# A decoder step on 8 NeuronCores: the sums of weight quarters of the first feed-forward layer made by adding DMAs instead of by POOL

## The chip, the cores and the metric

The kernel runs on all eight cores of one Trainium2 chip. Every core runs the same program on its own share of the positions; nothing is exchanged between them. The metric is the device time of the slowest core, in microseconds (us).

## What is computed

The reference is one inference step of a two-layer decoder: a diagonal state-space layer, a gated projection, a first feed-forward layer, then a dilated windowed attention with shared keys and values, and a second feed-forward layer. The case is about the first feed-forward layer alone, which is

```python
def sqrelu_mlp(x, w_up, w_down):
    return jnp.square(jax.nn.relu(x @ w_up)) @ w_down
```

with `x` the normed activations, `w_up` of 1024x4096 and `w_down` of 4096x1024, all in float32. The result is added to the residual stream.

## The kernel before

**Precision.** A float32 operand is split into a high and a low part of a faster format. ACT makes the high part (a copy that rounds), DVE the low part (operand minus high part), and PE adds three products: high x high, high x low, low x high. So each piece of weight costs ACT one pass and DVE one pass before PE can use it.

**Seven products instead of eight.** The layer is cut into eight chunks `c` of 512 hidden columns, each with an UP block (from `x` to the hidden values) and a DOWN block (back to the residual stream). In a block the weight is a 2x2 matrix of quarters `a11, a12, a21, a22`, each 128x1024 numbers (512 KB), and the activations are a 2x2 matrix of quarters `b11..b22` (columns are halved, 322 each). A scheme with seven block products is used. Its seven left factors are three plain quarters and four sums of quarters (`S1 = a21+a22`, `S2 = S1-a11`, `S3 = a11-a21`, `S4 = a12-S2`), and its right factors are sums of activation quarters. One of the seven products is called an item below: U0 to U6 in an UP block, D0 to D6 in a DOWN block, 24 matmuls of 322 columns each. There are 15 such blocks (the last DOWN block is done plainly), 105 items, 2520 matmuls.

**Who makes the sums of weights.** SP loads two 1 MB tiles a block (`w_split`, line 1497) into a ring of three places RAW0 to RAW2. POOL forms the four sums with `a_sum` (line 1554), into two buffers S1 and S2 and over a quarter in the ring. ACT's `a_hi` (line 1694) and DVE's `a_lo` (line 2005) then split each quarter or sum, four and three to four items ahead of PE.

**Who makes the sums of activations.** For the UP blocks they are made once, ahead (XT, XBH, XBL). For each DOWN block POOL forms four with `b_sum` (line 1567) from the squared hidden values HR, ACT takes their high part with `b_hi` (line 1757) and DVE the low part with `b_lo` (line 2066), into two buffers BOP that change places from item to item. D1 is the first item whose right factor comes from `b_sum`: it needs `b_sum(c, 0)`, `b_hi(c, 1)` and `b_lo(c, 1)`, and `b_sum(c, 0)` itself needs the hidden quarter that item U5 completes.

**Results.** DVE reads the two PSUM slots of every DOWN item and adds them to the residual stream (`read`, line 2082); in an UP block `take_up` on DVE (line 2062) and ACT makes hidden values (relu and square, lines 1742 and 1744). A DOWN item may start in its PSUM slots only after DVE read the item two places before.

**The order of work.** Each engine runs a list that is written out by hand, in order, with semaphores between the lists. POOL's list for a chunk was: four `a_sum` of UP, three of DOWN, `b_sum` 0, the fourth `a_sum` of DOWN, `b_sum` 1 to 3. POOL's list therefore mixes sums of weights, which are made ahead, with sums of activations, which PE will want within two items.

Of the kernel before, what the change touches and what calls it, by code (L numbers as in the profile page):

```python
# [1183 lines left out]
class Layers:


    def __init__(self, nc, m):
# [164 lines left out]
def layers_phase(nc, m, block, s, a, outs, states_out):  # L1352
# [98 lines left out]
    def weights(c, kind):  # L1451

        n = N_GLU + 4 * c + 2 * kind
        (a11, a12), (a21, a22) = ((s.ring[x % N_RAW][:, 0:1024], s.ring[x % N_RAW][:, 1024:2048]) for x in (n, n + 1))
        s1, s2 = s.s1[:], s.s2[:]
        return (a11, s1, a12, s1, a21, s2, a22) if kind else (a11, s1, s2, a12, a21, s1, a22)
# [63 lines left out]
    def ring_in(i):  # L1520

        r = ring_slot(i)
        before = len([n for n in range(N_TILE0) if n % N_RAW == r]) if r < N_RAW else 0
        return s.w_in[r], 16 * (before + sum(1 for x in range(i + 1) if ring_slot(x) == r))
# [3 lines left out]
    def _(pool):  # L1528
# [8 lines left out]
        def a_sum(c, kind, x):  # L1537

            n, made = N_GLU + 4 * c + 2 * kind, 4 * (2 * c + kind)
            a11, a12, a21, a22 = (s.ring[i % N_RAW][:, lo:lo + 1024] for i in (n, n + 1) for lo in (0, 1024))  # L1540
            if x == 0:
                for i in (n, n + 1):
                    pool.wait_ge(s.w_in[i % N_RAW], 16 * (i // N_RAW + 1))
            else:
                pool.wait_ge(s.a_made, made + x)

            if x < 2 and made:
                before = (c, UP) if kind else (c - 1, DOWN)
# [30 lines left out]
        for c in range(N_CHUNK):  # L1579
            for x in range(4):  # L1580
                a_sum(c, UP, x)
            if c == 0:
                xt(pool, nc.gpsimd.tensor_tensor, 2)
                xt(pool, nc.gpsimd.tensor_tensor, 3)

                for k in (KT - 2, KT - 1):
                    pool.wait_ge(s.squared, k + 1)
                    pool.wait_ge(s.gathered, k - 1)
                    nc.gpsimd.tensor_tensor(s.sqa[:, 0:COLS], s.sqa[:, 0:COLS], s.sq[:], ALU.add).then_inc(s.gathered, 1)
            if c == N_SEVEN:  # L1590
                break
            for x in range(3):
                a_sum(c, DOWN, x)
            b_sum(c, 0)
            a_sum(c, DOWN, 3)
            for x in range(1, 4):
                if c == 0:
# [1413 lines left out]
```

## Time and profile before

| what | value |
|---|---|
| median of 3 runs | 1139.14 us (1138.28 to 1139.3) |
| profiled execution, its own time | 1142.11 us |
| its span on the slowest core (core 3) | 1140.3 us |
| spans of the other cores | 1125.7 to 1137.5 us |
| PE busy on that core | 1015.4 us, 89% of the span |
| DVE / ACT / POOL busy | 820.1 / 486.5 / 377.1 us |
| read from HBM | 114.50 MB |

The profile gives each engine's instructions with start, duration and the idle time before them, and names what ended that idle time. Times in the trace count from the span's start. The layer of this case runs from 274.1 us (first matmul of U0 of chunk 0) to 707.2 us. "RAW", "S", "WH", "WL" are the loaded tiles, the sums, and the high and low parts of weights; "HR", "TMP", "BOP" the hidden quarters, their sums, and their split form.

### The profile page before, as it was taken

To read this page: it belongs to the slowest core of one execution; us is meant where nothing else is said; L and a number is where in the kernel's file an instruction comes from. 1 tells how busy PE (TensorE), PEld (TensorE's weight loads), DVE (VectorE), ACT (ScalarE), POOL (GpSimd) and SP (SyncE) were. 2 spreads that over 40 slices of the span, in tenths; PEclk is the share of its full clock that TensorE was granted. 3 is DMA by queue.
4 is the path that set the end of the run, shared out by engine and by line. 5 is a ranking of instruction groups with operands and counts; after the bars stand their busy time and mean duration, and the time that the engine had idled before them with its cause. 6 is when DMAs were issued, how large, how long until landed. Compare 5 with 4: busy or idle time off the path is not lost.

```text
span 1140.3 us, 20056 instructions; the slowest of 8 cores (1125.7 to 1140.3 us)
## 1 busy us (share of the span) xinstructions
PE 1015.4 (89%) x8312; PEld 976.0 (86%) x8312; DVE 820.1 (72%) x1156; ACT 486.5 (43%) x717; POOL 377.1 (33%) x307
## 2 busy tenths in 40 slices
PE   4682989999789899999898988999989998999996
PEld 3572989999689899889898988999978886999996
DVE  7998832355989879797979697764446655799664
ACT  5460462234433445353544445353112232666552
POOL 6970910022594656463636461241200000000000
PEclk9886999999899999999999999999979998999987
DMA  7007114210213131312222222211982312677620
GB/s 205 1 23 176 41 64 162 75 43 32 74 38 112 37 112 37 111 47 102 74 75 74 75 75 103 106 38 37 306 267 75 112 38 91 258 254 251 254 75 24
DMA packets 19674, 118.47 MB, mean 104 GB/s; under 512 B 3040, under 2 KB 4960, under 8 KB 6528
## 3 DMA queue, kind: packets, MB, share of 16 engines
q1 hardware_dynamic: 17328, 109.62, 28.1%
q0 software_dynamic: 1104, 6.52, 1.7%
q10 hardware_dynamic: 1152, 1.05, 0.6%
q8 instruction: 66, 1.08, 0.4%
q14 instruction: 24, 0.20, 0.1%
HBM read 114.50 MB, written 2.68 MB: 103 GB/s over the span
## 4 chain that ended last, share of the span: by engine, by line
PE 47%; DVE 16%; issue 10%; DMA 5%; POOL 4%; ACT 2%; DVEq 0%; POOLq 0%; ACTq 0%
PE PS L2758 10%; DVE WL L2005 5%; PE PS L2461 5%; PE PS L2464 5%; PE PS L2462 5%; DVE H L2082 4%; PE PS L2759 4%; PE PS L2633 3%; DMA SMASK<-c_smask 3%; POOL S L1554 2%; DVE BOP L2066 2%; PE PS L2675 2%; DMA RAW<-w_split 2%; PE PS L2715 2%; PE PS L2513 1%
## 5 line engine op out<-in xcount | busy, mean ns | idle before, releaser
L2513 PE MATMUL PS<-XBH,WH 128*128 128x322 f32 x448 | 141.8, 316 | 12.8 <-DVE HR L2062 7.5
L2495 PE MATMUL PS<-BOP,WH 128*128 128x322 f32 x392 | 124.9, 319 | 30.9 <-DVE H L2082 24.2
L2514 PE MATMUL PS<-XBL,WH 128*128 128x322 f32 x448 | 140.7, 314 | 0.0
L2515 PE MATMUL PS<-XBH,WL 128*128 128x322 f32 x448 | 140.6, 314 | 0.0
L2497 PE MATMUL PS<-BOP,WL 128*128 128x322 f32 x392 | 123.0, 314 | 0.0
L2496 PE MATMUL PS<-BOP,WH 128*128 128x322 f32 x392 | 122.6, 313 | 0.0
L2495 PEld LDWEIGHTS PS<-BOP,WH 128*128 128x128 f32 x392 | 75.0, 191 | 37.1 <-issue 37.1
L2513 PEld LDWEIGHTS PS<-XBH,WH 128*128 128x128 f32 x448 | 86.0, 192 | 15.0 <-DVE WL L2005 8.4
L2005 DVE TENSOR_TENSOR WL<-RAW,WH 128x1024 fp32r<-128x1024 f32 x60 | 91.1, 1524 | 3.3 <-ACT WH L1694 3.3
L1694 ACT ACTIVATE WH<-RAW 128x1024 fp32r<-128x1024 f32 x60 | 62.9, 1049 | 55.6 <-PE PS L2497 34.2
L2514 PEld LDWEIGHTS PS<-XBL,WH 128*128 128x128 f32 x448 | 86.3, 193 | 0.0
L2515 PEld LDWEIGHTS PS<-XBH,WL 128*128 128x128 f32 x448 | 85.9, 192 | 0.0
L2461 PE MATMUL PS<-XH,WH 128*128 128x322 f32 x272 | 82.5, 311 | 0.7 <-PEq L2808 0.7
L2462 PE MATMUL PS<-XL,WH 128*128 128x322 f32 x272 | 82.7, 311 | 0.0
L1554 POOL TENSOR_TENSOR S<-RAW 128x1024 f32<-128x1024 f32 x15 | 39.5, 2633 | 124.9 <-DMA RAW<-w_split 122.2
L2758 PE MATMUL PS<-HIDX,PIECE 128*128 128x328 f32 x256 | 75.3, 380 | 0.0
L2496 PEld LDWEIGHTS PS<-BOP,WH 128*128 128x128 f32 x392 | 75.3, 192 | 0.0
L2497 PEld LDWEIGHTS PS<-BOP,WL 128*128 128x128 f32 x392 | 75.0, 191 | 0.0
L2005 DVE TENSOR_TENSOR WL<-S,WH 128x1024 fp32r<-128x1024 f32 x45 | 65.9, 1465 | 8.7 <-ACT WH L1694 8.7
L2758 PE MATMUL PS<-XMX,PIECE 128*128 128x328 f32 x256 | 67.9, 351 | 1.2 <-DVE XMX L2351 1.2
L2066 DVE TENSOR_TENSOR BOP<-HR,BOP 128x644 fp32r<-128x644 f32 x28 | 47.9, 1712 | 23.9 <-ACT BOP L1757 23.5
L2759 PE MATMUL PS<-HIDX,PIECE 128*128 128x164 f32 x256 | 64.3, 251 | 0.0
(434 smaller groups left out, 2831.7 us busy)
## 6 DMA issues: line engine op xcount, KB each, us to landing
RAW<-w_split SPq DMA_DIRECT2D x46, 1024.0 KB, 4.8
RAW<-w_whole SPq DMA_DIRECT2D x26, 1024.0 KB, 6.1
RING<-w_whole SPq DMA_DIRECT2D x22, 1024.0 KB, 5.3
U<-x_turned SPq DMA_DIRECT2D x4, 1040.0 KB, 13.6
H<-x_cols SPq DMA_DIRECT2D x1, 2576.0 KB, 10.8
MASK<-c_mask POOLq DMA_DIRECT2D x1, 1728.0 KB, 13.1
KC<-cache_k POOLq DMA_DIRECT2D x1, 1152.0 KB, 20.3
VCACHE<-cache_v POOLq DMA_DIRECT2D x1, 1152.0 KB, 26.9
```

The source lines that it names most:

```text
L2005: tt(quarter(s.wl, i), weights(c, kind)[p], f32(quarter(s.wh, i)), ALU.subtract).then_inc(s.w_lo, 1)
L2066: tt(s.bop[:, p % 2, 1], hidden()[p], f32(s.bop[:, p % 2, 0]), ALU.subtract).then_inc(s.b_lo, 1)
L2461: mm(out, wh, xh[:, k, c], start=(k == 0), stop=False)
L2462: mm(out, wh, xl[:, k, c], start=False, stop=False)
L2495: mm(out, wh[:, at], bh[:, k], start=(k == 0 and p not in ONTO[DOWN]), stop=False, skip_group_check=True)
L2496: mm(out, wh[:, at], bl[:, k], start=False, stop=False, skip_group_check=True)
L2497: ins = mm(out, wl[:, at], bh[:, k], start=False, stop=(k == 1), skip_group_check=True)
L2513: mm(out, wh[:, at], bh[:, k], start=(k == 0 and p not in ONTO[UP]), stop=False, skip_group_check=True)
L2514: mm(out, wh[:, at], bl[:, k], start=False, stop=False, skip_group_check=True)
L2515: ins = mm(out, wl[:, at], bh[:, k], start=False, stop=(k == KT // 2 - 1), skip_group_check=True)
L2758: mm(z_wide(z), w[:, 0, k % KT], x[:, k].rearrange("p a n -> p (a n)"), start=(k == first), stop=False)
L2759: ins = mm(z_wide(z)[:, QC:], w[:, 1, k % KT], xh[:, k], start=False, stop=(k == last))
```

## The change

The seven left factors of a block each get a place of their own. There are eight places of 512 KB (PART0 to PART7: the six halves of the ring and the two sum buffers), and item `i` uses place `i % 8`. SP loads one quarter into the place of every item (table `PLAIN`), so 105 loads of 512 KB stand where 30 loads of 1 MB stood. For the four sums of a block POOL then issues a DMA that adds a second operand onto the place (table `ONTO_SUM`): two of the four read a quarter from HBM, two read another item's finished sum in its place. To make every step an addition the signs of the scheme are changed: sums of activations turn into differences the other way round or the reverse, DVE's reads of four of the seven DOWN items subtract instead of add, and two of the relu take scale -1. These edits keep the number and shape of DVE's and ACT's instructions. An adding DMA waits for the plain load of its place, for the sum that it reads, and for the adding DMA before it of the same number. A place is loaded again when DVE has split the item in it and the sums that read it have landed.

```diff
+N_ITEM = 14 * N_SEVEN + 7
+N_PLACE = 8
+A11, A12, A21, A22 = range(4)
+PLAIN = ((A11, A21, A11, A12, A11, A12, A22), (A11, A21, A12, A12, A11, A11, A22))
+ONTO_SUM = ({1: A22, 2: ("sum", 1), 4: A21, 5: ("sum", 2)}, {1: A22, 4: A21, 5: ("sum", 1), 3: ("sum", 5)})
...
+        for i in range(N_ITEM):
+            if i >= N_PLACE:
+                item_free(i - N_PLACE)
+            elif i >= 2:
+                sp.wait_ge(s.w_lo, w_.raw_free((5, 6, 7)[i // 2 - 1]))
+            sp.dma_start(s.place[i % N_PLACE][:], part(i, PLAIN[i // 7 % 2][i % 7])).then_inc(s.part_in[i % N_PLACE], 16)
...
-        def a_sum(c, kind, x):
...
-            out, u, v, op = ((s1, a21, a22, ALU.add), (s2, s1, a11, ALU.subtract), (a21, a11, a21, ALU.subtract), (s1, a12, s2, ALU.subtract))[x]
-            nc.gpsimd.tensor_tensor(out, u, v, op).then_inc(s.a_made, 1)
+        def add_part(c, kind, p):
+
+            i = item(c, kind, p)
+            onto = ONTO_SUM[kind][p]
+            if isinstance(onto, tuple):
+                x = item(c, kind, onto[1])
+                summed(pool, x)
+                src = s.place[x % N_PLACE][:]
             else:
-                pool.wait_ge(s.a_made, made + x)
...
+                src = part(i, onto)
+            pool.wait_ge(s.part_in[i % N_PLACE], part_count(i))
+            n, count = sum_of(i)
+            if count > 16:
+                pool.wait_ge(s.sum_in[n], count - 16)
+            pool.dma_start(s.place[i % N_PLACE][:], src, accum_op=ALU.add).then_inc(s.sum_in[n], 16)
...
+        for c in range(N_SEVEN):
+            for p in (1, 4, 5, 3):
+                add_part(c, DOWN, p)
+            for p in (1, 2):
+                add_part(c + 1, UP, p)
             for x in range(4):
-                a_sum(c, UP, x)
...
                 b_sum(c, x)
+                if x >= 2:
+                    add_part(c + 1, UP, x + 2)
```

**POOL, one chunk, the kernel before.** This is POOL's list from the sums of one UP block to the end of the chunk (L1554 is `a_sum`, L1567 `b_sum`; the bracket names the semaphores waited for).

```order
L1554 TENSOR_TENSOR S1_93<-RAW1_57 128x1024 [waits la_w_lo,la_w_in1,la_w_in0]
L1554 TENSOR_TENSOR S2_94<-S1_93,RAW0_56 128x1024 [waits la_w_lo,la_a_made]
L1554 TENSOR_TENSOR RAW1_57<-RAW0_56,RAW1_57 128x1024 [waits la_a_made]
L1567 TENSOR_TENSOR TMP_62<-HR_91 128x644 [waits la_b_lo,la_hid_sq]
L1554 TENSOR_TENSOR S1_93<-RAW0_56,S2_94 128x1024 [waits la_w_lo,la_a_made]
L1567 TENSOR_TENSOR HR_91<-HR_91 128x2x322 [waits la_t_made,la_hid_sq]
L1567 TENSOR_TENSOR TMP_62<-HR_91,TMP_62 128x644 [waits la_t_made,la_hid_sq]
L1567 TENSOR_TENSOR TMP_62<-HR_91,TMP_62 128x644 [waits la_b_lo,la_t_made,la_hid_sq]
```

**POOL, one chunk, the changed kernel.** The same place (L1615 is `add_part`, L1628 `b_sum`; la_w_in0 to 6 and la_part_in7 tell of the plain loads, la_sum_in0 to 3 of landed sums).

```order
L1615 DMA PART4_97<-w_split 128x1024 [waits la_sum_in0,la_w_in0]
L1615 DMA PART7_100<-w_split 128x1024 [waits la_sum_in2,la_part_in7]
L1615 DMA PART0_93<-PART4_97 128x1024 [waits la_sum_in3,la_w_in3,la_sum_in0]
L1615 DMA PART6_99<-PART0_93 128x1024 [waits la_sum_in1,la_w_in1,la_sum_in3]
L1615 DMA PART3_96<-w_split 128x1024 [waits la_sum_in0,la_w_in5]
L1615 DMA PART4_97<-PART3_96 128x1024 [waits la_sum_in1,la_w_in0,la_sum_in0]
L1628 TENSOR_TENSOR TMP_62<-HR_91 128x644 [waits la_b_lo,la_hid_sq]
L1628 TENSOR_TENSOR HR_91<-HR_91 128x2x322 [waits la_t_made,la_hid_sq]
L1628 TENSOR_TENSOR TMP_62<-HR_91,TMP_62 128x644 [waits la_t_made,la_hid_sq]
L1615 DMA PART6_99<-w_split 128x1024 [waits la_sum_in2,la_w_in1]
L1628 TENSOR_TENSOR TMP_62<-TMP_62,HR_91 128x644 [waits la_b_lo,la_t_made,la_hid_sq]
L1615 DMA PART7_100<-PART4_97 128x1024 [waits la_sum_in3,la_part_in7,la_sum_in1]
```

The first four rows are the sums of D1, D4, D5 and D3, the next two those of U1 and U2 of the following chunk. All six now stand in POOL's list ahead of the first `b_sum` of the chunk, and the sixth waits for the fifth to land (la_sum_in0).

**SP, the kernel before and the changed one,** a few rows in the middle of the layer.

```order
L1497 DMA RAW1_57<-w_split 128x2048 [waits la_a_made,la_w_lo]
L1497 DMA RAW2_58<-w_split 128x2048 [waits la_w_lo]
L1497 DMA RAW0_56<-w_split 128x2048 [waits la_a_made,la_w_lo]
L1497 DMA RAW1_57<-w_split 128x2048 [waits la_w_lo]
L1497 DMA RAW2_58<-w_split 128x2048 [waits la_a_made,la_w_lo]
```

```order
L1556 DMA PART0_93<-w_split 128x1024 [waits la_sum_in3,la_w_lo]
L1556 DMA PART1_94<-w_split 128x1024 [waits la_w_lo]
L1556 DMA PART2_95<-w_split 128x1024 [waits la_w_lo]
L1556 DMA PART3_96<-w_split 128x1024 [waits la_w_lo]
L1556 DMA PART4_97<-w_split 128x1024 [waits la_sum_in1,la_w_lo]
L1556 DMA PART5_98<-w_split 128x1024 [waits la_w_lo]
L1556 DMA PART6_99<-w_split 128x1024 [waits la_w_lo]
```

SP's loads no longer wait for POOL's sums (la_a_made) but go one by one behind DVE's splits (la_w_lo), one load per item, eight items after the load of the same place; four in fourteen also wait for the landing of a sum that reads the place.

## Rows read from the trace of the kernel before

**Rows 1.** The page, part 1: busy time of the engines over the span.

```profile
PE 1015.4 (89%) x8312; PEld 976.0 (86%) x8312; DVE 820.1 (72%) x1156; ACT 486.5 (43%) x717; POOL 377.1 (33%) x307
```

**Rows 2.** Windows: chunk 0, chunk 1, chunks 2 to 6, last UP block.

```profile
core 3: us, PE busy (x) PEld busy (x) DVE busy (x) ACT busy (x) POOL busy (x), PEclk, DMA share, GB/s
274.10:350.10 76.00, 58.12 (x343) 55.86 (x341) 68.47 (x46) 33.55 (x38) 54.95 (x19) 0.91 0.16 56
350.10:408.40 58.30, 52.15 (x338) 51.22 (x337) 52.60 (x43) 25.45 (x30) 29.49 (x12) 0.97 0.20 73
408.40:682.20 273.80, 254.11 (x1683) 248.78 (x1682) 229.90 (x201) 126.68 (x150) 148.42 (x60) 1.00 0.22 78
682.20:707.20 25.00, 25.00 (x169) 24.76 (x168) 18.08 (x19) 11.16 (x13) 2.40 (x1) 1.00 0.24 85
```

**Rows 3.** Timeline of PE, chunk 5: first matmuls of D1 and D6.

```profile
602.55 0.39 PE L2495 MATMUL PS<-BOP,WH 128*128 128x322 f32 x1 [0.95 <-issue]
...
623.77 0.39 PE L2495 MATMUL PS<-BOP,WH 128*128 128x322 f32 x1 [2.30 <-DVE H L2082]
```

**Rows 4.** Timeline of POOL in chunk 5: start, duration, line, tiles.

```profile
589.11 2.41 POOL L1554 TENSOR_TENSOR RAW<-RAW,RAW 128x1024 f32<-128x1024 f32 x1
598.07 1.33 POOL L1567 TENSOR_TENSOR TMP<-HR 128x644 f32<-128x644 f32 x1 [6.55 <-ACT HR L1744]
599.36 2.40 POOL L1554 TENSOR_TENSOR S<-RAW,S 128x1024 f32<-128x1024 f32 x1
...
618.96 3.25 POOL L1554 TENSOR_TENSOR RAW<-RAW,RAW 128x1024 f32<-128x1024 f32 x1
```

**Rows 5.** Timeline of DVE in chunk 5.

```profile
590.38 1.83 DVE L2066 TENSOR_TENSOR BOP<-HR,BOP 128x644 fp32r<-128x644 f32 x1 [3.60 <-ACT BOP L1757]
592.13 1.21 DVE L2005 TENSOR_TENSOR WL<-RAW,WH 128x1024 fp32r<-128x1024 f32 x1
...
600.27 2.17 DVE L2066 TENSOR_TENSOR BOP<-TMP,BOP 128x644 fp32r<-128x644 f32 x1 [1.37 <-ACT BOP L1757]
...
612.45 0.82 DVE L2066 TENSOR_TENSOR BOP<-HR,BOP 128x644 fp32r<-128x644 f32 x1
613.19 1.55 DVE L2082 TENSOR_TENSOR H<-H,PS 128x644 f32<-128x644 f32 x2
...
619.88 3.00 DVE L2066 TENSOR_TENSOR BOP<-TMP,BOP 128x644 fp32r<-128x644 f32 x1
```

**Rows 6.** Timeline of ACT in chunk 5: the high part that D1 needs.

```profile
599.49 0.75 ACT L1757 ACTIVATE BOP<-TMP 128x644 fp32r<-128x644 f32 x1 [1.50 <-POOL TMP L1567]
```

**Rows 7.** SP's queue; DMA issues (KB each, us to landing); POOL's timeline of one issue.

```profile
q1 hardware_dynamic: 17328, 109.62, 28.1%
...
ROPE<-c_rope POOLq DMA_DIRECT2D x1, 644.0 KB, 6.7
...
k_dram<-KSB SPq DMA_DIRECT2D x1, 512.0 KB, 3.6
...
709.04 0.58 POOL L1605 DMA_DIRECT2D ROPE<-c_rope  x1 [23.62 <-DVE HR L2062]
```

**Rows 8.** Timeline of PE in chunk 0: first matmuls of U6 and D6.

```profile
309.77 0.60 PE L2513 MATMUL PS<-XBH,WH 128*128 128x322 f32 x1 [5.58 <-DVE HR L2062]
...
346.48 0.39 PE L2495 MATMUL PS<-BOP,WH 128*128 128x322 f32 x1 [2.45 <-DVE H L2082]
```

**Rows 9.** Windows over items U6 and D6 of chunk 0.

```profile
309.70:315.70 6.00, 5.93 (x24) 5.96 (x25) 3.69 (x4) 4.44 (x6) 2.09 (x2) 0.56 0.00 0
346.40:350.10 3.70, 3.62 (x25) 3.66 (x25) 3.70 (x4) 0.00 (x0) 1.44 (x1) 1.00 0.11 44
```

**Rows 10.** Timeline of DVE and POOL in chunk 0, ahead of U6.

```profile
299.15 3.40 DVE L2005 TENSOR_TENSOR WL<-RAW,WH 128x1024 fp32r<-128x1024 f32 x1
302.47 3.65 DVE L2000 TENSOR_TENSOR XBL<-XT,XBH 128x1288 fp32r<-128x1288 f32 x1
301.54 3.22 POOL L1554 TENSOR_TENSOR RAW<-RAW,RAW 128x1024 f32<-128x1024 f32 x1
```

More of the change, by code:

```diff
@@ L1075, with is_sum, sum_of, part_count @@
 UP, DOWN = 0, 1
+N_ITEM = 14 * N_SEVEN + 7
[3 more added lines that the diff above has]
+ONTO_SUM = ({1: A22, 2: ("sum", 1), 4: A21, 5: ("sum", 2)}, {1: A22, 4: A21, 5: ("sum", 1), 3: ("sum", 5)})
+def is_sum(i):
+    return i % 7 in ONTO_SUM[i // 7 % 2]
+def sum_of(i):
+    return sorted(ONTO_SUM[i // 7 % 2]).index(i % 7), 16 * (i // 7 + 1)
+def part_count(i):
+    return 16 * (i // N_PLACE + 1 + {2: 2, 4: 3, 6: 3}.get(i % N_PLACE, 0))
+def taken_by(i):
+    return [i - i % 7 + p for p, part in ONTO_SUM[i // 7 % 2].items() if part == ("sum", i % 7)]
 ONTO = ({3: 0, 5: 1, 6: 4}, {2: 0, 3: 1, 6: 4})
-S_OF = ({1: 1, 2: 2, 4: 3, 5: 4}, {1: 1, 3: 4, 4: 3, 5: 2})
+MINUS = (1, 4, 5, 6)
 T_OF, HID_OF = {1: 1, 4: 2, 5: 3, 6: 4}, {0: 1, 2: 4, 3: 2}
@@ L1449, in quarter_free, with part, summed, tile0_count @@
         return item_done(i - 4) if i >= 4 else o_.done("value", N_GLU - 2 + i // 2)
[L1451 to L1456, printed above, removed]
+    def part(i, x):
+        n = N_GLU + 4 * (i // 14) + 2 * (i % 14 // 7) + x // 2
+        return a["w_split"][n][:, 1024 * (x % 2):1024 * (x % 2) + 1024]
+    def summed(queue, i):
+        n, count = sum_of(i)
+        queue.wait_ge(s.sum_in[n], count)
+    def tile0_count(n):
+        tiles = sum(1 for x in range(n + 1) if x % N_RAW == n % N_RAW and not N_GLU <= x < N_GLU + 4 * N_SEVEN + 2)
+        parts = len(range((4, 6, 2)[n % N_RAW], N_ITEM, N_PLACE)) if n > N_GLU else 0
+        return 16 * (tiles + parts)
     def columns(x):
@@ L1522, in ring_in @@
         r = ring_slot(i)
[L1523 to L1524 removed]
+        if r < N_RAW:
+            before = tile0_count(max(n for n in range(N_TILE0) if n % N_RAW == r))
+        else:
+            before = 16 * len(range((0, 1, 3, 5)[r - N_RAW], N_ITEM, N_PLACE))
+        return s.w_in[r], before + 16 * sum(1 for x in range(i + 1) if ring_slot(x) == r)
     @block.gpsimd
@@ L1576, in lift @@
             nc.gpsimd.tensor_tensor(c_block(p), c_block(p), bc(s.ms[:, lo:lo + HALF], 1, 4), ALU.mult).then_inc(s.lifted, 1)
-        for c in range(N_CHUNK):
-            for x in range(4):
-                a_sum(c, UP, x)
[L1582 to L1597, printed above, removed]
+        for p in (1, 2, 4, 5):
+            add_part(0, UP, p)
+        xt(pool, nc.gpsimd.tensor_tensor, 2)
+        xt(pool, nc.gpsimd.tensor_tensor, 3)
+        for k in (KT - 2, KT - 1):
+            pool.wait_ge(s.squared, k + 1)
+            pool.wait_ge(s.gathered, k - 1)
+            nc.gpsimd.tensor_tensor(s.sqa[:, 0:COLS], s.sqa[:, 0:COLS], s.sq[:], ALU.add).then_inc(s.gathered, 1)
+        for c in range(N_SEVEN):
[3 more added lines that the diff above has]
+                add_part(c + 1, UP, p)
+            for x in range(4):
+                if c == 0 and x:
                     if x == 1:
@@ L1688, in a_hi @@
             act.wait_ge(s.done, quarter_free(i))
-            if p in S_OF[kind]:
-                act.wait_ge(s.a_made, 4 * (2 * c + kind) + S_OF[kind][p])
-            else:
-                n = N_GLU + 4 * c + 2 * kind + (p == 6)
-                act.wait_ge(s.w_in[n % N_RAW], 16 * (n // N_RAW + 1))
-            copy(quarter(s.wh, i), weights(c, kind)[p], ACT.Copy).then_inc(s.w_hi, 1)
+            if is_sum(i):
+                summed(act, i)
+            else:
+                act.wait_ge(s.part_in[i % N_PLACE], part_count(i))
+            copy(quarter(s.wh, i), s.place[i % N_PLACE][:], ACT.Copy).then_inc(s.w_hi, 1)
         def ahead_hi(c, kind, p):
@@ L2004, in a_lo @@
             dve.wait_ge(s.w_hi, w_.done("block", c, kind, p))
-            tt(quarter(s.wl, i), weights(c, kind)[p], f32(quarter(s.wh, i)), ALU.subtract).then_inc(s.w_lo, 1)
+            tt(quarter(s.wl, i), s.place[i % N_PLACE][:], f32(quarter(s.wh, i)), ALU.subtract).then_inc(s.w_lo, 1)
         def ahead_lo(c, kind, p):
@@ L2081, in read @@
                 else:
-                    ins = tt(dst, dst, both(o), ALU.add)
+                    ins = tt(dst, dst, both(o), ALU.subtract if p in MINUS else ALU.add)
                 ins.then_inc(s.dve_out, 1)
```

67 lines of the change are left out of this document (35 added, 32 removed).

## The prediction

> **What bounds the kernel now.** The page's first part comes first: PE is busy for 89% of the span and POOL for 33% [rows 1], so POOL is not a bound by its load. Whether POOL's work matters is read from the layer itself. The windows cut it at the chunks [rows 2]. The last UP block runs undisturbed: PE busy 25.00 of 25.00 us, granted clock 1.00, seven items, so an item costs 25.0/7 = 3.57 us and a chunk of fourteen 50.0 us. Against that chunk 0 takes 76.0 us (26.0 over), chunk 1 58.3 us (8.3 over) and chunks 2 to 6 together 273.8 us, 23.8 over or 4.8 each. The layer holds 58 us that PE does not need, and no edit of the sums can give back more.
>
> Where the 4.8 us sit is read from PE's timeline of chunk 5 [rows 3]: PE is idle for 2.30 us ahead of D6, released by DVE's read of a result, and for 0.95 us ahead of D1; the rest are waits of a few tenths. Then DVE and POOL side by side [rows 4, 5]. A low part of BOP costs DVE 0.82 us when POOL is quiet (at 612.45) and 3.00 us at 619.88, where POOL's sum that began at 618.96 ran to 622.21. The reader is to see that DVE's two-input operations stand still while POOL sums weights. With POOL quiet a DOWN item costs DVE 1.21 + 0.82 + 1.55 = 3.58 us [rows 5], just PE's 3.57; with a weight sum beside it, DVE is late and PE waits for the read. So POOL's weight sums cost time through DVE.
>
> **What is removed.** 60 sums of weights leave POOL. The wait of 2.30 us ahead of D6 should go, and so should the few tenths; I leave 0.4 us a chunk for the `b_sum`s that stay and still hold DVE. In chunk 0 a split that took 3.40 us instead of 1.21 (2.2 us) and an operation at 302.47 that stood until POOL's sum ended at 304.76 (2.3 us) lie ahead of U6 [rows 10], whose wait of 5.58 us ends with DVE [rows 8]: I take 4.5 us off it. After that wait the item took 6.00 us at a granted clock of 0.56 [rows 9], 2.4 us more than 3.57; a wait of 2.45 us ahead of D6 left the clock at 1.00 and the item at 3.70. So with U6's wait down to about 1 us its slow start goes too, and D6's 2.45 us as in the other chunks: 4.5 + 2.4 + 2.45 = 9.4 us.
>
> **What is added off the path.** SP issues 105 loads of 512 KB for 30 of 1 MB, POOL 60 adding DMAs. DVE's and ACT's instructions keep their number and shape, so the changed signs cost nothing. The SP queue moved 109.62 MB in 28.1% of the span [rows 7], 342 GB/s, so 512 KB hold the DMA engines for 1.53 us. A chunk has 14 loads and 8 adds: 33.7 us if an add costs as much as a load, 45.9 if twice, against a chunk of over 50. Loads have eight items of lead. Both are hidden, unless an add costs three times a load or more (below).
>
> **What is added on the path.** POOL's list now holds the adds of U1 and U2 of the next chunk ahead of `b_sum` 0. U1's place is the one D0 leaves, so its load waits for DVE's split of D0; U2's add waits for U1's to land; and `b_sum` 0, which D1 needs at once, is queued behind both. In chunk 5 the split of D0 began at 592.13 and took 1.21 us, behind a BOP of 1.83 us that will take 0.82 [rows 5]: its end moves from 593.3 to 592.3. The load: 3.6 us, the 512 KB that SP moved elsewhere [rows 7]. Then U1's add, X us from issue to landing. Then the issue of U2's, 0.6 us by the row of an issue [rows 7]. From `b_sum` 0 to D1 it is 602.55 - 598.07 = 4.48 us now [rows 3, 4]: 1.33 on POOL, 0.75 on ACT [rows 6], and 2.17 on DVE [rows 5], held by the weight sum of 599.36; at 0.82 us the way is 3.1 us. So D1 can begin at 592.3 + 3.6 + X + 0.6 + 3.1 = 599.6 + X, and D0 ends at 602.55 - 0.95 = 601.6. **PE waits X - 2.0 us ahead of D1, in each of seven chunks.**
>
> X stands in no row. From below, X is 3.6 us, the same size on SP's queue. The nearest row is POOL's own load of 644 KB, 6.7 us [rows 7]; less 0.4 us for the smaller size it is 6.3. An adding DMA also has to read its destination: if the two reads follow each other, 1.5 us more, 7.8. From above I take three times the transfer, 6.3 + 3.1 = 9.4 us. I take 7.0, between 6.3 and 7.8, because that row is of the same queue, and loads will share the engines more than they did there.
>
> The Trainium skill's page "DMA: Bandwidth & Descriptors" (Anatomy of one DMA, SWDGE path) fits a DMA from POOL's queue with about 2.0 us plus the bytes at 436 GB/s: an estimate of 3.2 us for X, with which the sum would end near the first rival's. For the 644 KB it would give 3.5 us where the trace has 6.7, so I go by the trace. The Trainium skill's "Collectives: The Full Stack" (The bandwidth ceiling) says that an add in the DMA goes at half the rate of a copy because it reads two sources; no run here shows it, and it would put X at the 7.8 above.
>
> **The sum**, with X = 7.0: the wait ahead of D1 is 5.0 us, near the 5.58 us that brought the slow clock, so 2.4 us follow it. A chunk is 5.0 + 2.4 + 0.4 = 7.8 us over 50.0.
> - Chunks 2 to 6: 5 x 7.8 - 23.8 = +15.2.
> - Chunk 1: 7.8 - 8.3 = -0.5.
> - Chunk 0: -9.4 + 5.0 + 2.4 = -2.0.
> - Last UP block: 0.
>
> Together +12.7 us on the profiled execution's 1142.1 us. That execution lies 3.0 us over the median of 1139.1; on the median the forecast is **1152 us, slower**. Changes under 0.2% (2.3 us) can't be told from none here.
>
> **Rivals.**
> - *The adds land fast.* One mechanism, X, decides, and the whole sign hangs on it: the sum falls by 7 us for each us of X and is zero at X = 5.2. At X = 3.6 PE waits 1.6 us ahead of D1, under the 2.45 us that left the clock alone; chunks cost 2.0 over 50: 10.0 - 23.8 = -13.8, chunk 1 -6.3, chunk 0 -9.4 + 1.6 = -7.8, together -28: **1111 us**. For it: the 6.7 us is a single load, and it may have stood behind one of SP's. Against: the same queue, the only row of its kind.
> - *It cancels.* X between 4.9 and 5.5: gain and new wait meet, **1139 us**, as the gain and the loss are of one size.
> - *The DMA engines become the bound.* If an add costs the engines four times a load, a chunk needs 14 x 1.53 + 8 x 6.13 = 70.5 us of them, more than PE does: 7 x 70.5 + 25.0 = 518 against 433 now, +85: **1224 us**. At three times, 58.2 us a chunk, they just fit, and X = 9.4 gives +29.5: 1169. For it: nothing here shows the price of an add. Against: loads alone keep the engines at 0.22 of their time [rows 2].
> - That the change doesn't do what it says is ruled out by POOL's list, where DMAs stand in place of the sums.
>
> **How the numbers follow.** X of 5.5 to 9.4 with engines to spare, as forecast: 0.49. Engines the bound or near it: 0.15. Both are slower, 0.64. X under 4.9, faster: 0.26. Cancelling: 0.10. The forecast case alone spans 1141 to 1169. Since cases of both signs count, the range goes from 1112, just above the fast end, to 1200, beyond the case of three times and short of the one of four; that leaves about 2 in 10 outside.
>
> **What would show it.** Right: no weight sum on POOL; BOP's low part near 0.82 us in D3 to D6; no wait ahead of D6; a wait of about 5 us ahead of D1 in each chunk, with a lower clock just behind it; `b_sum` 0 starting right behind an adding DMA's issue; adds landing after some 7 us. Wrong: if adds land within 4 us, or if DMA's busy share in chunks 2 to 6 goes over 0.9, or if U items wait for sums, the step on X or the one on hidden transfers has failed; if D6 still waits, the one on DVE.

## The result, and the profile after

The changed kernel takes **1210.14 us** (median of 5 runs, 1207.51 to 1212.8) against 1139.3 us for the kernel before, run beside it. The ratio is 1.0638, 95% interval 1.0616 to 1.0661: slower by 6.4%. The forecast was 1152 us with a range up to 1200: the sign was right, the size was not. The profiled execution took 1210.14 us with a span of 1208.4 us (core 1). Some executions, the profiled one of `b0_first` below among them, fell in a slower state of one die with a lower granted clock, and all ratios and intervals leave these out.

The page's first part of the changed kernel answers to [rows 1], its queues and DMA issues to [rows 7]:

```profile
PE 1006.9 (83%) x8312; PEld 972.0 (80%) x8312; DVE 767.1 (63%) x1156; ACT 486.1 (40%) x717; POOL 251.4 (21%) x307
...
q1 hardware_dynamic: 28128, 133.22, 34.3%
q0 software_dynamic: 9744, 37.98, 15.9%
...
PART<-w_split SPq DMA_DIRECT2D x105, 512.0 KB, 5.7
...
PART<-w_split POOLq DMA_DIRECT2D x30, 512.0 KB, 8.9
PART<-PART POOLq DMA_DIRECT2D x30, 512.0 KB, 7.3
```

POOL and DVE are relieved by 126 and 53 us, and PE is idle for more of the span. An adding DMA lands 7.3 to 8.9 us after its issue in the median.

The windows of the changed kernel answer to [rows 2]: chunk 0, chunk 1, chunks 2 to 6, last UP block.

```profile
core 1: us, PE busy (x) PEld busy (x) DVE busy (x) ACT busy (x) POOL busy (x), PEclk, DMA share, GB/s
272.04:363.45 91.41, 57.83 (x343) 55.81 (x341) 68.43 (x48) 33.34 (x38) 35.93 (x20) 0.83 0.48 121
363.45:430.30 66.85, 52.04 (x338) 51.58 (x337) 42.42 (x41) 25.33 (x30) 13.30 (x12) 0.90 0.71 168
430.30:763.69 333.39, 260.44 (x1683) 258.16 (x1681) 192.36 (x201) 126.62 (x150) 66.63 (x60) 0.88 0.71 172
763.69:788.75 25.06, 25.06 (x170) 24.79 (x168) 16.81 (x19) 11.19 (x13) 0.00 (x0) 1.00 0.37 126
```

Chunk 0 has lost 15.4 us, chunk 1 8.6 us and chunks 2 to 6 59.6 us, 83.6 in all. That is more than the 68.0 us between the two profiled executions, because the core of this trace is another: it enters the layer 2.1 us earlier, and behind the layer core 1 needs 419.7 us (1208.4 - 788.75), where core 3 of [rows 2] needed 433.1.

The loss sits at one place of each chunk, ahead of D1. Chunk 3 shows the chain: DVE's split of D0, SP's load of U1 (the first of the three issues in its row), POOL's timeline, and the first matmul of D1.

```profile
516.72 1.22 DVE L2063 TENSOR_TENSOR WL<-PART,WH 128x1024 fp32r<-128x1024 f32 x1
517.97 6.32 SPq L1556 DMA_DIRECT2D PART<-w_split  x3
...
513.93 0.88 POOL L1615 DMA_DIRECT2D PART<-PART  x1 [0.62 <-issue]
523.70 0.88 POOL L1615 DMA_DIRECT2D PART<-PART  x1 [8.89 <-DMA PART<-PART]
524.31 1.17 POOL L1615 DMA_DIRECT2D PART<-w_split  x1
537.19 0.87 POOL L1615 DMA_DIRECT2D PART<-PART  x1 [11.70 <-DMA PART<-w_split]
537.75 1.66 POOL L1628 TENSOR_TENSOR TMP<-HR 128x644 f32<-128x644 f32 x1
...
541.88 0.61 PE L2553 MATMUL PS<-BOP,WH 128*128 128x322 f32 x1 [14.79 <-issue]
```

The POOL rows are, in order, the adds of D5, D3, U1 and U2 and then `b_sum` 0. D3's add waits 8.89 us for D5's to land, U2's 11.70 us for U1's, and `b_sum` 0, which D1 needs, starts right behind. PE is idle for 14.79 us. The wait of 2.30 us ahead of D6 [rows 3] is gone: between chunk 1 and the end of the layer, PE waits 86.2 us in six waits ahead of D1, and 1.3 us for DVE's reads of results.

### The profile page after: what moved, and what is told of

The parts are those of the page before. It is cut to its first block, busy times and chain, and to the rows that moved or that the text cites. A ratio compares the mean times of both kernels' runs of the same rounds, so it can differ in the third digit from the quotient of the medians.

```text
span 1208.4 us, 20161 instructions; the slowest of 8 cores (1188.2 to 1208.4 us)
## 1 busy us (share of the span) xinstructions
PE 1006.9 (83%) x8312; PEld 972.0 (80%) x8312; DVE 767.1 (63%) x1156; ACT 486.1 (40%) x717; POOL 251.4 (21%) x307
## 3 DMA queue, kind: packets, MB, share of 16 engines
q0 software_dynamic: 9744, 37.98, 15.9%
q10 hardware_dynamic: 1152, 1.05, 0.5%
## 4 chain that ended last, share of the span: by engine, by line
PE 57%; issue 9%; DMA 2%; DVE 2%; ACT 1%; POOL 0%; DVEq 0%; ACTq 0%
PE PS L2816 9%; PE PS L2553 5%; PE PS L2571 5%; PE PS L2572 5%; PE PS L2573 5%; PE PS L2554 4%; PE PS L2555 4%; PE PS L2817 4%; PE PS L2691 3%; DMA SMASK<-c_smask 2%; PE PS L2733 2%; PE PS L2773 2%; PE PS L2519 2%; PE PS L2522 2%; PE PS L2520 2%
## 5 line engine op out<-in xcount | busy, mean ns | idle before, releaser
L2553 PE MATMUL PS<-BOP,WH 128*128 128x322 f32 x392 | 130.6, 333 | 114.1 <-issue 108.6
L2553 PEld LDWEIGHTS PS<-BOP,WH 128*128 128x128 f32 x392 | 80.5, 205 | 117.3 <-issue 117.3
L2063 DVE TENSOR_TENSOR WL<-PART,WH 128x1024 fp32r<-128x1024 f32 x105 | 129.8, 1242 | 18.1 <-ACT WH L1752 18.1
L1752 ACT ACTIVATE WH<-PART 128x1024 fp32r<-128x1024 f32 x105 | 109.5, 1050 | 73.2 <-PE PS L2573 33.9
L2554 PE MATMUL PS<-BOP,WH 128*128 128x322 f32 x392 | 128.4, 327 | 0.0
L2555 PE MATMUL PS<-BOP,WL 128*128 128x322 f32 x392 | 128.4, 327 | 0.0
L2124 DVE TENSOR_TENSOR BOP<-TMP,BOP 128x644 fp32r<-128x644 f32 x21 | 31.8, 1513 | 108.7 <-ACT BOP L1815 108.6
L2554 PEld LDWEIGHTS PS<-BOP,WH 128*128 128x128 f32 x392 | 80.8, 206 | 0.0
L1615 POOL DMA_DIRECT2D PART<-w_split x30 | 28.1, 948 | 230.6 <-DMA PART<-w_split 230.2
L1815 ACT ACTIVATE BOP<-TMP 128x644 fp32r<-128x644 f32 x21 | 15.6, 742 | 148.4 <-POOL TMP L1628 112.8
L2816 PE MATMUL PS<-XMX,PIECE 128*128 128x328 f32 x256 | 67.9, 351 | 1.2 <-DVE XMX L2409 1.2
L1615 POOL DMA_DIRECT2D PART<-PART x30 | 26.3, 878 | 202.1 <-DMA PART<-w_split 92.4
L2816 PE MATMUL PS<-HIDX,PIECE 128*128 128x328 f32 x256 | 67.5, 350 | 0.0
```

The costliest lines, as they stand in the source:

```text
L1615: pool.dma_start(s.place[i % N_PLACE][:], src, accum_op=ALU.add).then_inc(s.sum_in[n], 16)
L1752: copy(quarter(s.wh, i), s.place[i % N_PLACE][:], ACT.Copy).then_inc(s.w_hi, 1)
L2063: tt(quarter(s.wl, i), s.place[i % N_PLACE][:], f32(quarter(s.wh, i)), ALU.subtract).then_inc(s.w_lo, 1)
L2553: mm(out, wh[:, at], bh[:, k], start=(k == 0 and p not in ONTO[DOWN]), stop=False, skip_group_check=True)
L2554: mm(out, wh[:, at], bl[:, k], start=False, stop=False, skip_group_check=True)
L2555: ins = mm(out, wl[:, at], bh[:, k], start=False, stop=(k == 1), skip_group_check=True)
```

## Experiments

### The adds of U1 and U2 behind `b_sum` 0

POOL's list was the first suspect: only the order of its instructions changes in these three kernels. `down_first` moves U1's add to behind `b_sum` 1, and U2's and U4's to behind `b_sum` 3:

```
-            for p in (1, 4, 5, 3):
-                add_part(c, DOWN, p)
-            for p in (1, 2):
-                add_part(c + 1, UP, p)
+            for kind, p in ((DOWN, 1), (DOWN, 4), (DOWN, 5), (DOWN, 3),):
+                add_part(c + (kind == UP), kind, p)
...
-                if x >= 2:
-                    add_part(c + 1, UP, x + 2)
+                for kind, p in ((), ((UP, 1),), (), ((UP, 2), (UP, 4), (UP, 5),))[x]:
+                    add_part(c + (kind == UP), kind, p)
```

> The adds of the next chunk's U1 and U2 go behind b_sum 1 and b_sum 3 on POOL; D3's stays ahead of b_sum 0. Theory A (POOL's order: b_sum 0 stands behind adds that wait for landings): b_sum 0 follows D3's add at once (0.9 us after its issue, 1.7 long, 3.0 more to D1), so the wait ahead of D1 falls from 13 to 16 us to about 1.5 and the slow clock behind it goes: 1210 - 7 x 15 = about 1105, between 1090 and 1125. Theory B (the adds are too much for the 16 DMA engines, whatever the order): the wait turns up ahead of other items, D3 or U1 and U2, and the time stays above 1185.

Measured: 1124.52 us, 0.9884 of the kernel before (0.9841 to 0.9927). Its windows over chunks 2 and 3, and chunks 4 to 6:

```profile
409.33:515.40 106.07, 106.07 (x674) 106.07 (x673) 74.67 (x81) 51.01 (x60) 26.26 (x24) 0.89 0.89 218
515.40:678.50 163.10, 160.25 (x1011) 159.99 (x1009) 112.06 (x120) 76.57 (x90) 38.98 (x36) 0.89 0.85 209
```

PE is busy for all of 106.07 us: with the same adds and loads in another order there is no wait at all in chunks 2 and 3. Theory B falls, theory A stands. The time is at the upper end of A's range for two reasons, both taken up below: 14.59 us remain ahead of D1 in chunk 0, and the granted clock is 0.89, so that a chunk takes 53.0 us and not 50.0.

`b0_first` puts D3's add behind `b_sum` 0 as well (the first tuple ends at `(DOWN, 5)`, and `(DOWN, 3)` stands behind `x == 0`).

> As the run before, and D3's add goes behind b_sum 0 too. Theory A: no wait ahead of D1; D3's add is issued some 3 us later and lands 4.5 to 10 us after that, while D3 begins 7.1 us after D1: a wait of 0 to 3 us ahead of D3 instead. 1090 to 1120, within 1 per cent of the run before. Theory B: above 1185.

Measured: 1129.57 us, 0.9927 (0.9886 to 0.9968). The new wait ahead of D3 is 1.59 us in chunk 1 and under 0.3 elsewhere, as theory A had it; the time is 10 us above its range, and here too 14.78 us remain ahead of D1 in chunk 0. Nothing is gained by it.

`u2_behind` moves U2's add alone to behind `b_sum` 0.

> U2's add alone goes behind b_sum 0; U1's stays ahead. Theory A, and that of U1's add the landing is what counts: POOL still waits for U1's load (524.0 in chunk 3) but no longer for the landing of U1's add (536.9), so b_sum 0 begins near 525 and D1 near 529, 2 us after D0's end: about 1110, up to 1130. If the load or the earlier adds were the larger part of the wait: 1150 to 1185. Theory B: above 1185.

Measured: 1136.19 us, once. U2's one instruction, whose wait is that for the landing of U1's add, carries most of the loss: the waits ahead of D1 are 0 to 1.8 us. The time is 6 us above the bound, since U2's add now holds the later `b_sum`s and waits of 0.4 to 2.1 us stand ahead of D3 and D4 in chunks 1 to 6, and more in chunk 0.

### Why an add takes 12 us to land

`short_loads` shortens two of SP's loads, those of U2 and U3, which are issued beside U1's add; the rest of their weights is left out:

```
+            n = 16 if i > 14 and i % 14 in (2, 3) else 1024
-            sp.dma_start(s.place[i % N_PLACE][:], part(i, PLAIN[i // 7 % 2][i % 7]))...
+            sp.dma_start(s.place[i % N_PLACE][:, 0:n], part(i, PLAIN[i // 7 % 2][i % 7])[:, 0:n])...
```

> The loads of U2 and U3 (from chunk 1 on) bring 16 columns of 1024, so that part of the weights is left out; all else as in the changed kernel. If the two loads issued within a microsecond of U1's add are why it lands in 11 to 12.6 us and not in 4.5: it lands in 4.5 to 6.5, the wait ahead of D1 falls by 5 to 8 us in each chunk, 1155 to 1175. If it is D3's add ahead of it in the queue, or the memory that the eight cores share: the wait falls by less than 3 us, 1190 to 1205.

Measured: 1188.06 us, once; POOL's adds of D3, U1 and U2 in chunk 3:

```profile
515.33 0.88 POOL L1616 DMA_DIRECT2D PART<-PART  x1 [6.98 <-DMA PART<-PART]
517.92 0.88 POOL L1616 DMA_DIRECT2D PART<-w_split  x1 [1.71 <-DMA PART<-w_split]
524.73 0.87 POOL L1616 DMA_DIRECT2D PART<-PART  x1 [5.94 <-DMA PART<-w_split]
```

From the issue of U1's add to that of U2's it is 6.8 us here, 7.7 in the mean of the seven chunks; in the changed kernel 12.9, 12.0 in the mean. The waits ahead of D1 fall to 5.9 to 9.9 us in chunks 1 to 6, 7 us less each, as the first theory said. The time lies between the ranges of the two theories, as many items are slower here (granted clock 0.84 to 0.86 in chunks 2 to 6, against 0.88); with slow items the changed kernel itself waits less (`after_again`, below), and against that trace 4 us a chunk are gone.

`plain_adds` takes the addition out of the DMA (`accum_op=ALU.add` dropped).

> The changed kernel with each adding DMA as a plain one onto the same place (the sums are left out, so the second operand alone is used). If it is the doubled reads of the adds (328 against 159 ns for 4 KB) that make the transfers pile up, U1's add lands in 6 to 8 us in place of 11 to 12.6 and the wait ahead of D1 falls from 14 to 6 to 9 us: 1155 to 1180. If the number of transfers and their order alone count, the landings stay over 10 us and the time over 1190.

Measured: 1170.97 us, once; its queue rows, its issues and POOL's adds in chunk 3:

```profile
q0 software_dynamic: 9744, 37.98, 9.6%
...
PART<-w_split POOLq DMA_DIRECT2D x30, 512.0 KB, 6.0
PART<-PART POOLq DMA_DIRECT2D x30, 512.0 KB, 5.0
...
507.40 0.53 POOL L1615 DMA_DIRECT2D PART<-w_split  x1 [6.63 <-DMA PART<-w_split]
512.91 0.53 POOL L1615 DMA_DIRECT2D PART<-PART  x1 [4.99 <-DMA PART<-w_split]
```

The same bytes from POOL's queue hold the engines for 9.6% of 1169.2 us, 112 us, in place of 15.9% of 1208.4, 192 us: 80 us for 60 adds, 1.33 us each, near the 1.53 us of one 512 KB transfer. So an add costs the engines nearly one more transfer. The Trainium skill's "Collectives: The Full Stack" (The bandwidth ceiling) has the add of a reducing collective read two sources and go at half the rate of a copy; this run agrees, as a packet of 4 KB takes 328 ns in the median of the adds and 159 ns without the addition. From U1's issue to U2's it is 5.5 us, 6.3 in the mean, and the waits ahead of D1 are 5.3 to 7.1 us in chunks 1 to 6: the double reads weigh at least as much as the two loads beside them.

Neither run changes one thing alone. In the changed kernel D3's add is issued 0.5 to 1.1 us ahead of U1's, in `short_loads` 0.6 to 2.6 us and in `plain_adds` 1.5 to 7.4 us, so the share of D3's add is in both differences and was not taken apart. What U1's add meets is seen in the changed kernel's trace: while it is under way in chunk 3, the engines move 512 KB for it, 512 KB for D3's add and 1024 KB of loads. PE stands still meanwhile:

```profile
530.00:532.00 2.00, 0.00 (x0) 0.00 (x0) 0.00 (x0) 0.00 (x0) 0.00 (x0) 0.50 1.07 260
```

The DMA share is 1.07 here, and 0.89 to 1.07 from 526 to 534 us: the engines have no pause. U2's add, issued when all that is over, meets nothing and lands in 4.4 to 4.5 us in each of the seven chunks. An estimate from these rows: 4.5 us, plus 2.9 for D3's add and twice 1.7 for the loads (what they hold the engines for, below), is 10.8 us; U1's add lands after 10.6 to 12.7 us.

### What the removed sums had cost

`short_sums` is the kernel before with POOL's sums cut from chunk 4 on:

```
+            w = 16 if c >= 4 else 1024
-            nc.gpsimd.tensor_tensor(out, u, v, op).then_inc(s.a_made, 1)
+            nc.gpsimd.tensor_tensor(out[:, 0:w], u[:, 0:w], v[:, 0:w], op).then_inc(s.a_made, 1)
```

> The kernel before, with POOL's weight sums from chunk 4 on over 16 columns of 1024, so that these sums are left out there; chunks 2 and 3 stand beside it in the same run with full sums. By the prediction (the sums hold VectorE, and 0.4 of some 5 us lost per chunk stays without them) chunks 4 to 6 take 50.0 to 50.6 us where chunks 2 and 3 take 54.8, and chunk 7's items are unchanged: some 14 us less in all. If VectorE waits for other work, chunks 4 to 6 stay above 53 us.

Measured: 1111.67 us, once; its windows over chunks 2 and 3, and chunks 4 to 6:

```profile
408.44:515.60 107.16, 101.17 (x675) 99.45 (x673) 90.44 (x81) 50.67 (x60) 52.64 (x24) 1.00 0.22 79
515.60:666.21 150.61, 149.85 (x1010) 149.17 (x1009) 114.03 (x122) 76.02 (x90) 26.15 (x36) 1.00 0.24 85
```

Without the sums a chunk takes 150.61 / 3 = 50.2 us, against 53.6 beside it (chunk 3 already profits at its end: the sums of chunk 4's UP items run there). The step on the removed cost holds to 0.2 us. The time fell by 24.6 us, more than the 14 expected: chunks 4 to 6 take 14.9 us less than in `before_again` below (165.50 us), chunks 2 and 3 5.0 us less, at a granted clock of 1.00 for 0.96, and the rest lies outside them.

`before_again` and `after_again` are the two kernels as they are, for their traces on the chips used here.

> The kernel before as it is, for its trace on this chip. In its first trace a U item of 24 matmuls takes 3.55 us at full clock; in the kernels with the waits taken out many take 3.96. If the slower items come with the denser work, this trace has 3.55 again; if they belong to the chip, it has 3.96 here too and the time is that of before all the same.

> The changed kernel as it is, for its trace on this chip. If the items of 3.96 us (granted clock 0.9) in the reordered kernels come with the chip and the adds' traffic, it has them too, some 10 us in all, and lies at 1210 to 1222; if they come with the missing waits alone, it has 3.55 as in its first trace, and 1207 to 1213.

Measured: 1131.77 and 1206.62 us, once each. Most U items of the kernel before still take 3.55 us (some in chunks 1, 2 and 6 take 3.96); in the changed kernel about half of them in chunks 1 to 6 take 3.96. Yet its time is no longer: the waits ahead of D1 are 10.3 to 13.4 us in chunks 1 to 6 here, 13.0 to 16.3 in its first trace. The chain of adds sets the end, so a slower PE only waits less.

### Chunk 0: VectorE shut out

In chunk 0 of the changed kernel PE waits 22.41 us ahead of D1, and one DVE operation there takes 11.28 us; the low part of BOP cost 0.82 us with POOL quiet [rows 5]. DVE's row and POOL's beside it:

```profile
321.22 11.28 DVE L2124 TENSOR_TENSOR BOP<-TMP,BOP 128x644 fp32r<-128x644 f32 x1 [13.72 <-ACT BOP L1815]
...
318.13 0.87 POOL L1615 DMA_DIRECT2D PART<-PART  x1 [9.99 <-DMA PART<-w_split]
318.69 1.66 POOL L1628 TENSOR_TENSOR TMP<-HR 128x644 f32<-128x644 f32 x1
319.98 6.10 POOL L1637 TENSOR_TENSOR H<-H,MS 128x1288 f32<-128x1288 f32 x2
325.71 1.86 POOL L1628 TENSOR_TENSOR HR<-HR 128x644 f32<-128x644 f32 x1
327.21 3.21 POOL L1637 TENSOR_TENSOR H<-H,MS 128x1288 f32<-128x1288 f32 x1
330.07 1.74 POOL L1628 TENSOR_TENSOR TMP<-HR,TMP 128x644 f32<-128x644 f32 x1
339.75 0.89 POOL L1615 DMA_DIRECT2D PART<-w_split  x1 [7.94 <-DMA PART<-w_split]
```

DVE stands from 321.22 to 332.50, until POOL pauses. All eight cores show it, with 11.27 to 11.29 us. The rows H<-H,MS are POOL's four lifts, which scale the residual stream in this chunk alone. In the kernel before, the same lifts run without a pause too, and DVE gets its turn between any two of them. `calm_lifts` adds pauses to `down_first`:

```
                     if x == 1:
+                        pool.wait_ge(s.b_lo, 2)
                         lift(1)
+                    if x < 3:
+                        pool.wait_ge(s.b_lo, x + 2)
                     lift(x + 1)
```

> The kernel with U1's and U2's adds behind b_sum 1 and b_sum 3, and in chunk 0 each of POOL's first three lifts waits until VectorE has made one more operand of the D items. In that kernel, and in the changed one, VectorE's operand for D1 takes 15.1 and 11.3 us in chunk 0, as long as POOL runs lifts without a pause. If that is what holds D1 there, the wait ahead of D1 in chunk 0 falls from 14.6 us to under 2 us and 10 to 14 us go: 1107 to 1118. If the lifts are merely later and hold the operands behind, the stall comes up ahead of D2 to D6 and the time stays within 4 us of 1124.5.

Measured: 1116.90 us, 0.9833 (0.9796 to 0.9871). The wait ahead of D1 falls to 0.25 us and the time is inside the first theory's range, but 6.86 us come up ahead of D4, as the second had it. DVE, then POOL:

```profile
322.24 2.18 DVE L2125 TENSOR_TENSOR BOP<-HR,BOP 128x644 fp32r<-128x644 f32 x1
...
325.81 8.48 DVE L2064 TENSOR_TENSOR WL<-PART,WH 128x1024 fp32r<-128x1024 f32 x1
...
321.18 2.55 POOL L1628 TENSOR_TENSOR HR<-HR 128x644 f32<-128x644 f32 x1
323.68 0.88 POOL L1615 DMA_DIRECT2D PART<-w_split  x1
324.51 3.05 POOL L1637 TENSOR_TENSOR H<-H,MS 128x1288 f32<-128x1288 f32 x1
```

Up to U1's add (323.68) the two engines take turns; behind it DVE stands for 8.48 us (four of the eight cores show such a hold, of 7.1 to 8.5 us). That gave theory C: a DMA issue on POOL is what changes it. `one_pause` leaves the first of the three waits and moves U1's add of chunk 0 behind `b_sum` 3.

> As the kernel with all of U1's and U2's adds behind b_sum 1 and 3, but in chunk 0 POOL waits once, ahead of its first lift, until VectorE has made D1's operand, and issues no DMA from there to the end of b_sum 3. In the run with three waits VectorE took turns with POOL until POOL issued U1's add, and was held 8.5 us after it. Theory C (a DMA issue that POOL's next instructions follow without a pause is what shuts VectorE out until POOL pauses): no VectorE operation of chunk 0 takes over 4.5 us, the waits ahead of D1 to D6 come to under 4 us, 1105 to 1113. If any run of POOL work without a pause shuts VectorE out: one operation of 10 us or more again, and 1118 to 1126.

Measured: 1122.31 us, 0.9856 (0.9828 to 0.9885). No DVE operation of chunk 0 takes over 4.2 us, and none beside the lifts over 2.6, with a single wait; chunk 0 takes 67.9 us (77.0 in `down_first`). Theory C holds there; the waits ahead of D1 to D6 sum to 5.9 us, not under 4. The time is where the other theory had it, not in theory C's range: U1's late add now delays chunk 1, which takes 62.3 us in place of 53.2.

`perm_late` and `perm_behind` try theory C on the kernel before, which has no adds: one load of POOL's queue is moved from its start to ahead of, or to behind, `b_sum` 0 of chunk 0.

```
             b_sum(c, 0)
+            if c == 0:
+                pool.dma_start(s.perm[:], a["c_perm"]).then_inc(s.tables_in, 16)
             a_sum(c, DOWN, 3)
```

> The kernel before, with one load of POOL's own queue (64 KB, PERM) moved from its start to just ahead of b_sum 0 of chunk 0; nothing else. Theory C: POOL runs from there to the end of the lifts without a pause, so one VectorE operation there takes 10 us or more (none took over 3.7 us), D1 or D2 is late by about as much, and the time rises by 6 to 15 us to 1142 to 1152. If the DMA has nothing to do with it: no such operation, within 4 us of 1136.

Measured: 1136.40 us, once, and no long operation, as expected if the DMA has nothing to do with it. Theory C had no test here: POOL waited 8.15 us behind the moved load, so its next operations did not follow at once.

> The kernel before, with its PERM load (64 KB, POOL's own queue) moved to directly behind b_sum 0 of chunk 0, where POOL's next sums and lifts follow without a pause (ahead of b_sum 0, as tried before, some 8 us of waiting came between). Theory C (POOL work that follows a DMA issue of POOL's without a pause shuts VectorE out until POOL pauses): one VectorE operation of 10 us or more in chunk 0, POOL's instructions overlapping each other by 0.1 to 0.4 us there, and 1142 to 1165. If VectorE and POOL still take turns (no operation over 4.5 us there): theory C falls, and the time is within 4 us of 1138.

Measured: 1141.71 us, once. DVE, then POOL:

```profile
317.34 17.27 DVE L2067 TENSOR_TENSOR BOP<-TMP,BOP 128x644 fp32r<-128x644 f32 x1
334.54 0.82 DVE L2067 TENSOR_TENSOR BOP<-HR,BOP 128x644 fp32r<-128x644 f32 x1
...
315.14 1.32 POOL L1566 TENSOR_TENSOR TMP<-HR 128x644 f32<-128x644 f32 x1 [8.84 <-ACT HR L1745]
316.41 0.76 POOL L1595 DMA_DIRECT2D PERM<-c_perm  x1
317.19 2.42 POOL L1553 TENSOR_TENSOR S<-RAW,S 128x1024 f32<-128x1024 f32 x1
...
334.78 1.87 POOL L1566 TENSOR_TENSOR TMP<-HR,TMP 128x644 f32<-128x644 f32 x1 [0.86 <-DVE BOP L2067]
```

One 64 KB load at that place makes the next DVE operation with two inputs last 17.27 us, until POOL pauses, and 16.0 us or more on each core; PE waits 14.74 us ahead of D1. The time is 5.4 us above the median of the kernel before and just outside the range of its runs there (1129.28 to 1140.82); that is a little less than expected, as some later waits of chunk 0 shrink. (The overlaps of POOL's instructions that the expectation named are under 0.1 us.)

`add_then_pause` is `one_pause` with U1's add behind the first lift and a wait behind the add.

```
                         lift(1)
+                        add_part(1, UP, 1)
+                        pool.wait_ge(s.b_lo, 4)
                     lift(x + 1)
```

> As the run with one pause, but U1's add for chunk 1 stands behind the first lift of chunk 0, with a wait of POOL behind it until VectorE has made D3's operand. Theory C: no VectorE operation over 4.5 us in chunk 0, its waits ahead of D1 to D6 some 6 to 8 us, and chunk 1 without the waits ahead of its U2, U3 and D1 (5.8 us and the slow items behind them): 1110 to 1118. If an add among the lifts shuts VectorE out though a pause follows: 1122 or more.

Measured: 1117.81 us, 0.9861 (0.9823 to 0.9899), inside theory C's range; no DVE operation of chunk 0 takes over 4.2 us. Its waits ahead of D1 to D6 sum to 10.1 us there, more than expected. It and `calm_lifts` can't be told apart; both beat the kernel before by 1.4 to 1.7%.

## Why the prediction was right in sign and wrong in size

- **The removed cost: right.** No weight sum on POOL, no wait ahead of D6, U6's wait of 5.58 us [rows 8] now 1.19 us, and 50.2 us a chunk without the sums where 50.4 was forecast.
- **The place of the new wait: right.** It is ahead of D1 in all seven chunks, through U1's load, U1's add, U2's add and `b_sum` 0.
- **The size of X: the step that failed.** The prediction took 7.0 us, and 9.4 at most. Chunk 3 term by term: from the end of D0's split (517.94) to the issue of U1's add 6.37 us for the 3.6 of the load (such loads land in 5.7 us in the median here); from there to U2's issue 12.88 for X = 7.0; to `b_sum` 0 0.56 for 0.6; from there to D1 4.13 for 3.1. D0 covers 9.15 us of it (9.3 forecast). Together 14.79 us of wait for 5.0, and X alone is 5.9 of the 9.8 between, the load 2.8. Over the layer, the waits ahead of D1 in chunks 1 to 6 are 86.2 us for the 30.0 forecast, and chunk 0 is 17.4 us over its forecast: together 73.6 us, where the layer as a whole missed by 70.9 (83.6 for 12.7).
- **The row behind X: misread.** POOL's own load [rows 7] did not run alone. SP's queue has a load of 1 MB issued 1.0 us ahead of it:

```profile
708.03 8.04 SPq L1497 DMA_DIRECT2D RAW<-w_split  x2
```

  That load landed at 714.14 us, and the packets of POOL's load run only from 713.0 to 715.1 us. So the 6.7 us hold a wait behind SP's load, as the first rival supposed. An add alone lands in 4.4 to 4.5 us and one in the bunch in 10.6 to 12.7: X is no property of the transfer but of what is issued beside it, and that 7.0 came near the medians of all adds (7.3 and 8.9) is luck. With the loads cut short or the second reads gone, X and the issue behind it come to 7.7 or 6.3 us, near the 7.6 forecast. In `down_first` U1's add follows D3's by 3.9 us or more and lands in 6.2 to 7.7 us (10.4 in one chunk), which is the X of the prediction. That the bunch makes X is shown; how it divides among its members is an estimate.
- **The transfers as hidden: right in the sum, wrong in what follows from it.** The windows give 0.71 x 333.39 / 5 = 47.3 us of DMA engines a chunk, where 45.9 was the sum for an add that costs twice a load. By queue, 8 adds hold them for 22.9 us and the loads for 23.9, so an add costs 2.9 us and a load 1.7. So the third rival, engines as the bound, did not come, and `down_first` runs the same traffic at a DMA share of 0.89 without PE waiting. But engines that are free on the average don't make one transfer land early: the step treated load and landing apart, and landing is what POOL's list waits for.
- **The links ahead of it: missed.** SP's load of U2 and D3's add both wait for the landing of D5's add, the load of U3 stands behind that of U2 in SP's list, and U1's load landed in the same microsecond. So D3's add, the two loads and U1's add were all issued at 523.5 to 524.3 us in chunk 3. No sign that the prediction named for being wrong looked for adds slower than 9.4 us.
- **The slow clock behind the wait: right.** D1's 24 matmuls in chunk 3 took 5.90 us at a granted clock of 0.57, 2.3 us over 3.57, for the 2.4 forecast.
- **Chunk 0: wrong in sign,** +15.4 us for -2.0. Of the 22.41 us ahead of D1, 10.5 are the DVE operation that POOL shut out (11.28 for 0.82), a mechanism that no term had; the 11.9 that remain are near the wait of the other chunks.
- **The estimate of 3.2 us for X** that the Trainium skill's "DMA: Bandwidth & Descriptors" (Anatomy of one DMA, SWDGE path) gave is met by a plain transfer alone: in `plain_adds` the DMA of U2, with nothing beside it, landed in 2.9 us in each of the seven chunks. With the addition it took 4.4 to 4.5 us, and U1's, in the bunch, 10.6 to 12.7. Going by the row was nearer, and still too low.

What stays open is the clock of the reordered kernels, below.

## What to carry to other kernels

When work moves from an engine to DMAs that the same engine issues, look at what stands behind each issue in that engine's list: one add that waits for another's landing made PE wait some 14 us a chunk here, and moving it behind the next sum took that wait to under 2 us. A landing time holds only for the traffic it was read in (adds of one size took 4.4 us and 12.7 us here): look at what else is issued beside the row, and beside the place that it is carried to, not only at the mean load of the engines. And where POOL's operations follow a DMA issue of its own without a pause, VectorE was shut out for as long as POOL stayed busy, so leave a wait there.

## What the runs showed of the hardware

- **POOL and VectorE.** Without a DMA issue ahead of them POOL's operations and DVE's with two inputs take turns (2.1 to 2.5 us for 0.82 to 1.21). Behind an issue that POOL's next operations follow at once, DVE stood for 8.48, 11.28, 15.08 and 17.27 us, until POOL's run of operations ended, and for 13.3 to 18.1 us in `u2_behind` and 16.0 in `b0_first`; with plain DMAs (`plain_adds`) it is 11.29 us as well, so the addition is not needed for it. In `calm_lifts` only four of the eight cores show it, and why is open. The Trainium skill's "SBUF — State Buffer" (SBUF: two separate sides; Who interferes with whom) says that of a VectorE operation with two SBUF inputs and a GpSimd operation that reads SBUF the one that starts first locks the other out for a whole instruction. The turns agree; the long holds last over four to seven POOL operations. Why an issue ahead changes it was not tried.
- **The clock of dense work.** In one set of runs on one chip, `short_sums` ran chunks 4 to 6 at a granted clock of 1.00 (50.2 us a chunk), and `calm_lifts`, as dense, at 0.89 in the mean (53.0 us, items of 3.55 and 3.96 us in turn). Behind the window of `calm_lifts` stand two shorter ones of `down_first`, which show what such a mean is made of:

```profile
510.50:669.45 158.95, 158.95 (x1009) 158.95 (x1009) 113.03 (x121) 76.96 (x90) 38.44 (x36) 0.89 0.88 215
...
440.00:450.00 10.00, 10.00 (x70) 10.00 (x69) 8.67 (x10) 6.03 (x7) 2.71 (x3) 1.00 0.68 134
530.00:542.00 12.00, 12.00 (x75) 12.00 (x74) 5.88 (x6) 8.01 (x10) 2.29 (x4) 0.82 0.80 181
```

  PE is busy throughout in all three; the lower clock comes without a wait ahead of it. 0.82 is neither of the two levels (1.2 GHz is 0.50, 2.4 GHz is 1.00). In `calm_lifts`, too, stretches of 0.81 and 1.00 follow each other. DMA shares of 0.24 and 0.88 go with the two kernels, but traffic alone does not decide: the changed kernel's first trace has no such stretch at a share of 0.71, its second has, and `before_again` has items of 3.96 us at 0.21. Whether it is the traffic, the chip or both is not settled. It takes 2.8 us a chunk from what the better orders could give.
